# A transformer layer with 32 experts on one core: the router worked out pair by pair inside the output projection, and its overflow tables between the weight splits

## The chip, the core and the metric

The kernel runs on one core of a Trainium2 chip. The number compared is the device time of one execution in microseconds, the median of several runs. Lower is better. The core has TensorE (matmul, PE in the rows, its weight loads PEld), VectorE (DVE), ScalarE (ACT), GpSimd (POOL) and SyncE (SP, which here only issues transfers). Each engine works through its own list of instructions; semaphores order the engines among each other.

## What is computed

One layer over 1024 tokens of width 1024, in fp32. First a token mixer (attention, two convolution branches, gates, an output projection), then a mixture of experts. Each is added to 2^(1/4) times its input and normalised. The change is in the router, which picks for each token the best of eight groups of four experts and in it the best two:

```python
def grouped_moe(x, w_router, b_router, w_up, w_down):
    logits = (xt @ w_router).astype(jnp.float32) + b_router.astype(jnp.float32)
    probs = jax.nn.softmax(logits, axis=-1).reshape(T, N_GROUPS, EXPERTS_PER_GROUP)
    vals, idx = lax.top_k(probs, TOP_K)
    best = jnp.argmax(vals.sum(-1), axis=-1)
    sel_vals = jnp.take_along_axis(vals, best[:, None, None], axis=1)[:, 0]
    gates = sel_vals / jnp.sum(sel_vals, axis=-1, keepdims=True)
...
    def expert_block(args):
        xb, e = args
        a, g = jnp.split(xb @ w_up[e], 2, axis=-1)
        return (jax.nn.silu(g) * a) @ w_down[e]
```

Each token goes to two experts, so 2048 rows are spread over 32 experts, each of which has a 1024x1024 `w_up` and a 512x1024 `w_down`.

## The kernel before

All matmuls of consequence run in three passes: an fp32 operand is split into a high part (ScalarE, a copy that rounds) and a low part (VectorE, the difference), and high x high, high x low and low x high are added up.

**Output projection.** The 1024 tokens are eight tiles of 128. For each tile TensorE multiplies (`project`, eight k steps); VectorE adds the residual (`residual`), normalises to `x1` (`norm6`, with one square root on ScalarE) and splits the input of the tile after next (`split_ms`). After six of the eight k steps of tile t TensorE transposes `x1` of tile t-1 (`route_x`), ScalarE copies it out, and behind tile t the router matmul of tile t-1 follows (`route_mm`). VectorE adds the bias to each tile's logits (`take_logits`). SyncE stores `x1` and fetches expert weights; GpSimd stores the scaled `x1`, on which the experts' results are added up later.

**Routing.** When all eight tiles have logits, VectorE runs one chain over all of them at once, each link waiting for the last: softmax, best two of each group, best group, gates, then (with two matmuls on TensorE against a triangle and a square of ones) the rank of each token in its expert, the blocks, and the operands of sixteen table matmuls. The result is `tok_tab` and `gate_tab`: for each block of 128 rows, which token is in which row and with what gate. Block b < 32 belongs to expert b. Tokens beyond 128 of one expert go to overflow blocks from 32 on, of which there may be up to 16; their number is known only at run time (`last_i`, `tail_i`, `turn_i`, `expert_i`).

**Expert stage.** `expert_step(b)` on TensorE runs twelve items: eight of the `w_up` of block b (s = 0 to 7, each six matmuls of 512 columns) and four of the `w_down` of block b-1 (s = 8 to 11). Between them stand the transposes of the hidden layer (L999) and of the gathered tokens of block b+1 (`transpose_x`, L993). `step(b)` on VectorE makes the low parts in the same order, `e_lo` for each item (L1735), and at its end `hidden(b)` and `split_x(b + 1)`. High and low parts have six places, so VectorE and ScalarE can be at most six items ahead. Raw weights come by transfers of 1 MB, two items each, into a ring of 14 places; `fetch(k)` for k from 14 on waits until transfer k-14 has been split (`e_all`). Places 0 to 11 of the ring can be filled before the stage as their memory comes free, 12 and 13 after the tables. GpSimd gathers the tokens of a block by an indirect transfer and adds the results back by another. Blocks up to 30 are written out, block 31 and any overflow block run in a register loop.

Of the kernel before, what the change touches and what calls it, by code (L numbers as in the profile page):

```python
# [28 lines left out]
FP32 = mybir.dt.float32  # L29
# [7 lines left out]
P = 128  # L37
# [33 lines left out]
RING_KB = (80, 88, 96, 104, 144, 152, 160, 168, 176, 184, 192, 132, 116, 64)  # L71
RRAW = len(RING_KB)
STATIC = NE - 1
ALPHA = 2.0 ** 0.25
# [26 lines left out]
def program(nc, x, w_in, b_forget, conv_w, conv_b, conv_ln_g, conv_ln_b, sc_w,  # L101
# [12 lines left out]
    with ctx:  # L114
# [76 lines left out]
        b_rt = at("b_rt", [P, NE], FP32, 65)  # L191
        logits = at("logits", [P, TT, NE], FP32, 65.125)

        kneg = at("kneg", [P, TT, NG, EPG], FP32, 66.125)
        gneg = at("gneg", [P, TT, NG], FP32, 67.125)
        thr = at("thr", [P, NE, TT - 1], FP32, 67.375)
        tri_b = at("tri_b", [P, P], BF16, 68.25)
        one_b = at("one_b", [P, P], BF16, 68.5)
        biota = at("biota", [P, NB1], FP32, 68.75)
        ones_e = at("ones_e", [P, NE], FP32, 69)  # L200
        tokm = at("tokm", [P, TT], FP32, 69.125)
        iota_p = at("iota_p", [P, P], FP32, 69.5)
# [168 lines left out]
        def _(sp):  # L371
# [102 lines left out]
            sp.dma_start(b_rt[:], b_router.partition_broadcast(P)).then_inc(par6_in, 16)  # L474
# [19 lines left out]
            for t in range(TT):  # L494
# [17 lines left out]
            fetch(13)
            sp.dma_start(lng2[:], ln2_g[0].partition_broadcast(P)).then_inc(par9_in, 16)
            sp.dma_start(lnb2[:], ln2_b[0].partition_broadcast(P)).then_inc(par9_in, 16)
            for k in range(RRAW, item(STATIC, 0) // 2):
                fetch(k)

            last_b = nc.sync.value_load(last_i[0:1, 0:1], min_val=NE - 1, max_val=NBLK - 1)

            def fetch_of(b, s, slot, src):  # L520
                sp.wait_ge(e_all, b * XT + s)
# [1280 lines left out]
```

## Time and profile before

| | us |
|---|---|
| median of three runs | 1707.38 (1706.53 to 1708.38) |
| profiled execution | 1705.15 |
| its span (first to last instruction) | 1703.4 |
| TensorE busy | 1583.9 (93%) |
| VectorE busy | 1166.2 (68%) |
| ScalarE busy | 833.3 (49%) |
| GpSimd busy | 238.0 (14%) |
| transfers | 329.27 MB, mean 193 GB/s |

The span has three stretches: up to 900 us the mixer's branches, then the output projection to 1012, the routing to 1075, and the expert stage with the final normalisation to the end. A share over the whole span says little, since the stretches have different limits: one has to ask in each what the last wait is for. In a timeline row the first number is the start, the second the time from the start of the first to the end of the last of the merged instructions, and the bracket the idle time of the engine ahead of it and what ended it. Busy times of TensorE are modelled at their ends, so starts are the safer figure.

### The profile page before, as it was taken

To read this page: it belongs to the slowest core of one execution; us is meant where nothing else is said; L and a number is where in the kernel's file an instruction comes from. 1 tells how busy PE (TensorE), PEld (TensorE's weight loads), DVE (VectorE), ACT (ScalarE), POOL (GpSimd) and SP (SyncE) were. 2 spreads that over 40 slices of the span, in tenths; PEclk is the share of its full clock that TensorE was granted. 3 is DMA by queue.
4 is the path that set the end of the run, shared out by engine and by line. 5 is a ranking of instruction groups with operands and counts; after the bars stand their busy time and mean duration, and the time that the engine had idled before them with its cause. 6 is when DMAs were issued, how large, how long until landed. Compare 5 with 4: busy or idle time off the path is not lost.

```text
span 1703.4 us, 20254 instructions
## 1 busy us (share of the span) xinstructions
PE 1583.9 (93%) x7646; PEld 1315.7 (77%) x7646; DVE 1166.2 (68%) x1348; ACT 833.3 (49%) x1125; POOL 238.0 (14%) x277
## 2 busy tenths in 40 slices
PE   7999999999999999999998982799999999999990
PEld 6788888888888888887887872588888888877770
DVE  3755868586666665423754548599999999888874
ACT  3113111216555554334311111588888888878765
POOL 0000000202122210000000220022221211222220
PEclk8999999999999999999999995899999999999995
DMA  4144535654234311411733544799999999999965
GB/s 156 40 90 65 124 74 83 80 109 122 75 100 119 94 51 64 147 44 47 242 121 132 197 147 165 288 369 375 378 367 355 362 352 349 356 353 363 341 229 208
DMA packets 156869, 329.27 MB, mean 193 GB/s; under 512 B 15805, under 2 KB 85437, under 8 KB 156776
## 3 DMA queue, kind: packets, MB, share of 16 engines
q1 hardware_dynamic: 140888, 289.70, 52.6%
q0 software_dynamic: 15888, 38.31, 7.4%
q8 instruction: 61, 1.00, 0.2%
q14 instruction: 32, 0.26, 0.0%
HBM read 296.75 MB, written 48.50 MB: 203 GB/s over the span
## 4 chain that ended last, share of the span: by engine, by line
PE 83%; DMA 9%; DVE 4%; ACT 2%; issue 0%; SPq 0%; POOL 0%; POOLq 0%; DVEq 0%; ACTq 0%
PE ps L714 52%; PE ps L986 22%; DMA e_raw<-in_w_up 4%; DMA e_raw<-in_w_down 4%; PE ps L815 2%; PE ps L800 2%; DVE e_lo L1735 2%; PE ps L993 1%; PE ps L953 1%; DMA x_raw<-in_x 1%; ACT zsq L1336 1%; PE ps L999 1%; ACT zsq L1332 0%; PE ps L945 0%; DMA xg<-x_d,tok_i 0%
## 5 line engine op out<-in xcount | busy, mean ns | idle before, releaser
L1735 DVE TENSOR_TENSOR e_lo<-e_raw,e_hi 128x1024 fp32r<-128x1024 f32 x376 | 436.6, 1220 | 43.2 <-ACT e_hi L1274 39.7
L1274 ACT ACTIVATE e_hi<-e_raw 128x1024 fp32r<-128x1024 f32 x376 | 368.6, 1051 | 38.8 <-DMA e_raw<-in_w_down 28.0
L714 PE MATMUL ps<-xt_hi,w_hi 128*128 128x512 f32 x896 | 303.7, 395 | 2.4 <-DVE xt_lo L1368 2.4
L714 PE MATMUL ps<-xt_lo,w_hi 128*128 128x512 f32 x896 | 299.4, 391 | 0.0
L714 PE MATMUL ps<-xt_hi,w_lo 128*128 128x512 f32 x896 | 299.3, 391 | 0.0
L714 PEld LDWEIGHTS ps<-xt_hi,w_lo 128*128 128x128 f32 x896 | 168.7, 188 | 36.0
L714 PEld LDWEIGHTS ps<-xt_hi,w_hi 128*128 128x128 f32 x896 | 168.6, 189 | 35.2 <-DVE xt_lo L1368 2.6
L714 PEld LDWEIGHTS ps<-xt_lo,w_hi 128*128 128x128 f32 x896 | 169.1, 189 | 33.2
L1401 DVE TENSOR_TENSOR w_lo<-w_raw,w_hi 128x512 fp32r<-128x512 f32 x136 | 95.0, 704 | 131.6 <-ACT w_hi L1059 128.2
L1059 ACT ACTIVATE w_hi<-w_raw 128x512 fp32r<-128x512 f32 x136 | 83.6, 628 | 201.1 <-PE ps L714 199.6
L986 PE MATMUL ps<-e_hi,xe_hi 128*128 128x512 f32 x512 | 162.9, 399 | 13.3 <-DVE e_lo L1735 10.9
L986 PE MATMUL ps<-e_hi,xe_lo 128*128 128x512 f32 x512 | 159.2, 392 | 0.0
L986 PE MATMUL ps<-e_lo,xe_hi 128*128 128x512 f32 x512 | 158.9, 392 | 0.0
L1441 DVE SCALAR_TENSOR_TENSOR conv<-upad,cols,conv 128x1024 f32<-128x1024 f32 x120 | 153.9, 1283 | 3.0
L986 PEld LDWEIGHTS ps<-e_hi,xe_hi 128*128 128x128 f32 x512 | 94.0, 190 | 34.4 <-issue 12.9
L986 PEld LDWEIGHTS ps<-e_lo,xe_hi 128*128 128x128 f32 x512 | 96.7, 189 | 20.7
L986 PEld LDWEIGHTS ps<-e_hi,xe_lo 128*128 128x128 f32 x512 | 96.7, 189 | 20.7
L1125 ACT ACTIVATE pt_hi<-ps 128x1024 fp32r<-128x1024 f32 (+3 forms) x64 | 41.7, 651 | 113.5 <-PE ps L800 113.2
L1449 DVE TENSOR_REDUCE rmax<-ps 128x1 f32<-128x1024 f32 (+3 forms) x64 | 48.4, 756 | 67.7 <-PE ps L791 67.7
L986 PE MATMUL ps<-e_hi,ht_hi 128*128 128x512 f32 x256 | 82.2, 402 | 3.3 <-DVE ht_lo L1747 3.2
L680 POOL DMA_INDIRECT z_d<-ye,row_i x32 | 54.4, 1700 | 182.0 <-ACT ye L1294 140.8
L986 PE MATMUL ps<-e_lo,ht_hi 128*128 128x512 f32 x256 | 79.0, 390 | 0.0
(273 smaller groups left out, 2292.3 us busy)
## 6 DMA issues: line engine op xcount, KB each, us to landing
e_raw<-in_w_up SPq DMA_DIRECT2D x128, 1024.0 KB, 21.5
e_raw<-in_w_down SPq DMA_DIRECT2D x64, 1024.0 KB, 21.9
w_raw<-in_w_in SPq DMA_DIRECT2D x64, 256.0 KB, 4.9
w_raw<-in_w_gate SPq DMA_DIRECT2D x48, 256.0 KB, 3.6
gates_d<-gate_t POOLq DMA_DIRECT2D x16, 512.0 KB, 3.6
gate_s<-gates_d SPq DMA_DIRECT2D x16, 512.0 KB, 3.7
qkv_d<-qkv POOLq DMA_DIRECT2D x12, 512.0 KB, 3.9
w_raw<-in_w_branch SPq DMA_DIRECT2D x24, 256.0 KB, 3.7
```

The costliest lines, as they stand in the source:

```text
L680: nc.gpsimd.indirect_dma_start(out=z_d, out_offset=bass.IndirectOffsetOnAxis(ap=row_i[:], axis=0), in_=ye[:], in_offset=None, compute_op=A ...
L714: last = nc.tensor.matmul(o(h, c1 - c0), st(k), mv(k, c0, c1), start=start and k == nk[0] and n == 0, stop=h in stop and k == nk[-1] and n ...
L800: last = nc.tensor.transpose(tiles(4)[:, k, :], prob[n % 2][:, k * P:(k + 1) * P], ident[:])
L815: last = nc.tensor.matmul(o_bank(j), v, p[n % 2][:, k, :], start=k == 0 and s == 0, stop=k == nk - 1 and s == 1)
L986: last = nc.tensor.matmul(ps[:, banks + h, :], st[:, s, :], w[:, s0 % RSPL, h * HALF:(h + 1) * HALF], start=s == 0 and m == 0, stop=s == n ...
L1059: nc.scalar.activation(w_hi[:, c % RING], w_raw[:, c % RING], ACT.Copy).then_inc(hi_ok, 1)
L1125: nc.scalar.activation(pt_hi[n % 2][:, 0:ntiles(r), (r % 2) * P:(r % 2 + 1) * P], tiles(4)[:, 0:ntiles(r), :], ACT.Copy).then_inc(pt_h, 1)
L1274: nc.scalar.activation(e_hi[:, (UPT + s) % RSPL, :], e_raw[r][:, s % 2, :], ACT.Copy).then_inc(e_h, 1)
L1401: nc.vector.tensor_tensor(w_lo[:, c % RING], w_raw[:, c % RING], w_hi[:, c % RING], ALU.subtract).then_inc(lo_ok, 1)
L1441: link(nc.vector.scalar_tensor_tensor(dst, upad[:, j:j + SEQ], col(ROW_CONVW + j, i), dst, ALU.mult, ALU.add))
L1449: nc.vector.tensor_reduce(rmax[:, n % 2:n % 2 + 1], s_bank(n)[:, 0:ntiles(ORDER[n % TT]) * P], AX.X, ALU.max, negate=True).then_inc(max_ok, 1)
L1735: nc.vector.tensor_tensor(e_lo[:, sp_, :], e_raw[raw_slot(b, s)][:, s % 2, :], e_hi[:, sp_, :], ALU.subtract).then_inc(e_all, 1)
```

## The change

- The routing is done for two tiles at a time inside the projection. `select(g)` (choice of group and experts, 25 operations on 8 to 64 elements per partition) stands on VectorE behind tiles 2, 4, 6 and, for the last pair, behind tile 7; `values(g)` (gates) behind 3, 5, 7 and the last; `ranks(g)` behind 4, 5 and the last two. ScalarE takes the exponentials from PSUM, 32 elements per tile, and reloads its function tables between square root and exponential.
- The bias comes by one more matmul per tile instead of `take_logits`. The rank in the expert comes whole from TensorE: a triangle matmul on the pair's choices and a ones matmul on the running sum of the tiles before, in one PSUM bank, with no additions on VectorE.
- The tables of blocks 0 to 31 come from twelve matmuls of the first three pairs (copied out by ScalarE) and four of the last.
- The tables of the overflow blocks are worked out in the expert stage. Parts 0 to 6 stand on VectorE behind blocks 1 to 7, sixteen pieces behind blocks 8 to 23, each with a matmul on TensorE, and the end behind block 25. They have one operand buffer.
- Gathers and scatters of blocks up to 31 are written out and read the tables directly; the loop on GpSimd starts at 32.
- Ring places 9 and 12 change memory. Fetches 0 to 3 and 9 are issued during the last three tiles, 10 and 11 behind the last, 12 behind the landing of the first gather, 13 behind the first overflow matmul.

The core of the diff (routing details of the chain that is removed are left out):

```diff
+            def route_rank(g):
+                pe.wait_ge(r_sel, g + 1)
+                rank = ps[:, 7, 0:GRP * NE]
+                nc.tensor.matmul(rank, tri_b[:], sel_b[:, g * GRP:(g + 1) * GRP, :].rearrange("p t e -> p (t e)"), start=True, stop=False)
+                nc.tensor.matmul(rank, one_b[:], prev_b[:, g * GRP:(g + 1) * GRP, :].rearrange("p t e -> p (t e)"),
+                                 start=False, stop=True).then_inc(r_cnt, 1)
...
+                if t in (4, 6):
+                    project(t, 0, 3)
+                    route_rank(t // 2 - 2)
+                    project(t, 3, SPLIT)
...
+            route_rank(2)
             route_x(TT - 1)
             route_mm(TT - 1)
+            route_table((0, 1, 2), 4 * NE).then_inc(r_tab, 1)
+            pe.wait_ge(tab_copy, 1)
+            route_rank(3)
+            route_table((3,), 6 * NE).then_inc(r_tab, 1)
+
+            def overflow_mm(i):
+                pe.wait_ge(o_vals, i + 1)
+                nc.tensor.matmul(ps[:, 7, 10 * NE:10 * NE + 2 * NOV], by_rank_o[:], vals_o[:].rearrange("p c b -> p (c b)"),
+                                 start=i == 0, stop=i == TOPK * TT - 1).then_inc(o_tab, 1)
...
             transpose_x(0)
+            pe.wait_ge(r_done, 2)
+            nc.tensor.matmul(ps[:, 7, 8 * NE:9 * NE], one_b[:], prev_b[:, TT, :], start=True, stop=True).then_inc(o_tab, 1)
...
             for b in range(1, STATIC):
                 expert_step(b)
+                if O_PIECE < b <= O_PIECE + TOPK * TT:
+                    overflow_mm(b - O_PIECE - 1)
```

```diff
+            sp.wait_ge(rt_mm, TT)
             fetch(11)
-            sp.wait_ge(r_done, 1)
+            sp.wait_ge(r_tab, 2)
+            sp.wait_ge(xg_in, 16)
             fetch(12)
+            sp.wait_ge(o_tab, 1)
             fetch(13)
```

```diff
+                if t == 4:
+                    ranks(0)
+                if t in (2, 4, 6):
+                    select(t // 2 - 1)
+                if t in (3, 5, 7):
+                    values(t // 2 - 1)
+                if t == 5:
+                    ranks(1)
+            ranks(2)
+            select(3)
+            values(3)
+            ranks(3)
...
+            def overflow_piece(i):
+
+                k, t = i // TT, i % TT
+                if i > 0:
+                    dve.wait_ge(o_tab, i + 1)
+                go(V.tensor_scalar(by_rank_o[:], iota_p[:], rmod[:, k, t:t + 1], None, ALU.is_equal))
+                go(V.tensor_scalar(vals_o[:, 0], biota[:], blk_o[:, k, t:t + 1], tokm[:, t:t + 1], ALU.is_equal, ALU.mult))
+                go(V.tensor_scalar(vals_o[:, 1], biota[:], blk_o[:, k, t:t + 1], gates[:, k, t:t + 1], ALU.is_equal, ALU.mult))
+                wait_all()
+                dve.sem_inc(o_vals, 1)
...
             for b in range(1, STATIC):
                 step(b)
+                if 1 <= b <= 7:
+                    overflow(b - 1)
+                if O_PIECE <= b < O_PIECE + TOPK * TT:
+                    overflow_piece(b - O_PIECE)
+                if b == O_PIECE + TOPK * TT + 1:
+                    overflow_tables()
```

`O_PIECE` is 8, `TT` 8, `TOPK` 2, `GRP` 2, `NE` 32, `NOV` 17 and `STATIC` 31.

How instructions stand on TensorE between the last router matmul and the first expert block, before (L945, L953 transposes and router, L970, L971 ranks, L976 tables, L993 gathered tokens, L986 experts):

```order
L945 MATMUL ps<-ident,x_125 128x128 [waits rt_c,x1_ok]
L945 MATMUL ps<-ident,x_125 128x128 x7
L953 MATMUL ps<-w_rt,x1t 128x32 [waits lg_ok,rt_c]
L953 MATMUL ps<-w_rt,x1t 128x32 x7
L970 MATMUL ps<-sel_b,tri_b 128x256 [waits r_const,r_sel]
L971 MATMUL ps<-sel_b,one_b 128x256
L976 MATMUL ps<-vals,by_rank 128x98 [waits r_vals]
L976 MATMUL ps<-vals,by_rank 128x98 x15
L993 MATMUL ps<-ident,xg 128x128 [waits xg_in]
L993 MATMUL ps<-ident,xg 128x128 x7
L986 MATMUL ps<-e_hi,xe_hi 128x512 [waits e_all,xe_l]
```

and now (L991 bias, L993 router, L999 and L1000 ranks, L1008 tables, L1052 gathered tokens, L1078 the counts for the overflow, L1045 experts):

```order
L991 MATMUL ps<-b_rt,one_f 128x32 [waits rt_c]
L993 MATMUL ps<-w_rt,x1t 128x32 x8
L1008 MATMUL ps<-vals,by_rank 128x64 [waits r_vals]
L1008 MATMUL ps<-vals,by_rank 128x64 x11
L999 MATMUL ps<-sel_b,tri_b 128x64 [waits r_sel,tab_copy]
L1000 MATMUL ps<-prev_b,one_b 128x64
L1008 MATMUL ps<-vals,by_rank 128x64 [waits r_vals]
L1008 MATMUL ps<-vals,by_rank 128x64 x3
L1052 MATMUL ps<-ident,xg 128x128 [waits xg_in]
L1052 MATMUL ps<-ident,xg 128x128 x7
L1078 MATMUL ps<-prev_b,one_b 128x32 [waits r_done]
L1045 MATMUL ps<-e_hi,xe_hi 128x512 [waits e_all,xe_l]
```

The wait for `r_vals` of all tiles is now two waits, and only four of the sixteen table matmuls stand behind the last.

VectorE from the end of block 9 to the start of block 10, before:

```order
L1743 TENSOR_TENSOR hid<-ps,sil 128x512 [waits sil_ok]
L1739 TENSOR_TENSOR xe_lo<-ps,xe_hi 128x1024 [waits xe_h]
L1735 TENSOR_TENSOR e_lo<-e_raw_184,e_hi 128x1024 [waits e_h] x2
L1735 TENSOR_TENSOR e_lo<-e_raw_185,e_hi 128x1024 [waits e_h] x2
L1735 TENSOR_TENSOR e_lo<-e_raw_186,e_hi 128x1024 [waits e_h] x2
```

and now:

```order
L1857 TENSOR_TENSOR hid<-ps,sil 128x512 [waits sil_ok]
L1853 TENSOR_TENSOR xe_lo<-ps,xe_hi 128x1024 [waits xe_h]
L1826 TENSOR_SCALAR by_rank_o<-iota_p,rmod 128x128 [waits o_tab]
L1827 TENSOR_SCALAR vals_o<-biota,blk_o,tokm 128x17
L1828 TENSOR_SCALAR vals_o<-biota,blk_o,gates 128x17
L1849 TENSOR_TENSOR e_lo<-e_raw_192,e_hi 128x1024 [waits r_chain,e_h]
L1849 TENSOR_TENSOR e_lo<-e_raw_192,e_hi 128x1024 [waits e_h]
L1849 TENSOR_TENSOR e_lo<-e_raw_193,e_hi 128x1024 [waits e_h] x2
```

Three operations and a wait for TensorE's `o_tab` stand between `xe_lo` and the first `e_lo` of the next block.

TensorE at the end of block 9, now; what raises `o_tab` is L1037:

```order
L1045 MATMUL ps<-e_lo,ht_hi 128x512 x2
L1045 MATMUL ps<-e_hi,ht_lo 128x512 x2
L1037 MATMUL ps<-vals_o,by_rank_o 128x34 [waits o_vals]
L1045 MATMUL ps<-e_hi,xe_hi 128x512 [waits e_all,hid_ok,xe_l]
L1045 MATMUL ps<-e_hi,xe_hi 128x512
L1045 MATMUL ps<-e_lo,xe_hi 128x512 x2
```

It stands behind the last `w_down` item of the block, where before the next block's `e_hi` followed at once.

## Rows read from the trace of the kernel before

**Rows 1.** Stretches: us, TensorE, PEld, VectorE, ScalarE, GpSimd busy, PEclk, DMA, GB/s

```profile
1040.00:1060.00 20.00, 6.06 (x32) 5.90 (x32) 17.02 (x39) 0.00 (x0) 0.94 (x1) 0.56 0.03 2
...
1092.00:1094.00 2.00, 1.98 (x5) 1.63 (x6) 2.00 (x2) 2.00 (x3) 0.36 (x1) 0.50 0.03 6
...
1300.00:1400.00 100.00, 100.00 (x476) 83.29 (x475) 91.34 (x85) 83.59 (x91) 22.11 (x24) 1.00 1.00 359
...
1500.00:1600.00 100.00, 94.45 (x438) 76.17 (x438) 85.42 (x79) 77.35 (x85) 24.47 (x21) 1.00 1.00 361
```

**Rows 2.** Timeline of all engines, from the last projection to the first expert matmul

```profile
1012.17 1.22 DVE L1582 SCALAR_TENSOR_TENSOR y<-x_res,ps 128x1024 f32<-128x1024 f32 x1 [7.67 <-PE ps L714]
...
1018.10 1.97 PE L945 MATMUL ps<-ident,x 128*128 128x128 f32 x8 [4.26 <-DVE x L1593]
...
1021.18 3.62 PE L953 MATMUL ps<-w_rt,x1t 128*128 128x32 f32 x16 [1.11 <-ACT x1t L1249]
...
1032.66 0.23 DVE L1646 TENSOR_TENSOR grp<-grp 128x64 f32<-128x64 f32 x1
...
1036.72 0.17 DVE L1661 TENSOR_TENSOR byt<-byt 128x8 f32<-128x8 f32 x1
...
1047.84 0.57 DVE L1705 TENSOR_TENSOR by_blk<-biota,blk_f 128x392 f32<-128x392 f32 x1
...
1052.78 6.06 PE L976 MATMUL ps<-vals,by_rank 128*128 128x98 f32 x32 [16.50 <-DVEq L1708]
...
1062.95 1.10 POOL L666 DMA_INDIRECT xg<-x_d,tok_i  x1 [0.99 <-POOL tok_i L662]
...
1070.56 1.97 PE L993 MATMUL ps<-ident,xg 128*128 128x128 f32 x8 [11.72 <-DMA xg<-x_d,tok_i]
...
1074.90 1.22 PE L986 MATMUL ps<-e_hi,xe_hi 128*128 128x512 f32 x2 [2.37 <-DVE xe_lo L1739]
```

**Rows 3.** Timeline of VectorE and TensorE in the projection

```profile
944.04 1.22 DVE L1582 SCALAR_TENSOR_TENSOR y<-x_res,ps 128x1024 f32<-128x1024 f32 x1 [5.68 <-PE ps L714]
...
949.83 2.12 DVE L1564 SCALAR_TENSOR_TENSOR ms_lo<-merged,ms_hi 128x512 fp32r<-128x512 f32 x2
...
957.68 1.22 DVE L1582 SCALAR_TENSOR_TENSOR y<-x_res,ps 128x1024 f32<-128x1024 f32 x1 [5.63 <-PE ps L714]
...
930.24 1.86 PE L953 MATMUL ps<-w_rt,x1t 128*128 128x32 f32 x16
```

**Rows 4.** Timeline of a steady expert block

```profile
1249.73 4.62 DVE L1735 TENSOR_TENSOR e_lo<-e_raw,e_hi 128x1024 fp32r<-128x1024 f32 x4
...
1252.99 1.12 ACT L1294 ACTIVATE ye<-ps,gate_tab 128x1024 f32<-128x1024 f32 x1 [0.64 <-PE ps L986]
...
1266.28 1.22 DVE L1739 TENSOR_TENSOR xe_lo<-ps,xe_hi 128x1024 fp32r<-128x1024 f32 x1 [0.60 <-ACT xe_hi L1278]
...
1270.48 0.62 PE L986 MATMUL ps<-e_hi,xe_hi 128*128 128x512 f32 x2
```

**Rows 5.** Timeline of TensorE, transposes of gathered tokens, blocks 22, 23 and 31

```profile
1476.47 1.03 PE L993 MATMUL ps<-ident,xg 128*128 128x128 f32 x8
...
1494.17 1.03 PE L993 MATMUL ps<-ident,xg 128*128 128x128 f32 x8
...
1646.20 1.03 PE L993 MATMUL ps<-ident,xg 128*128 128x128 f32 x8
```

**Rows 6.** Timeline of TensorE after idle times

```profile
1092.02 1.19 PE L986 MATMUL ps<-e_hi,xe_hi 128*128 128x512 f32 x2 [3.59 <-DVE e_lo L1735]
...
1095.35 0.62 PE L986 MATMUL ps<-e_lo,xe_hi 128*128 128x512 f32 x2
...
1656.31 0.72 PE L986 MATMUL ps<-e_hi,ht_hi 128*128 128x512 f32 x2 [3.18 <-DVE ht_lo L1747]
```

**Rows 7.** Timeline of GpSimd, the gather issued at 1089 us

```profile
1089.27 1.01 POOL L666 DMA_INDIRECT xg<-x_d,tok_i  x1 [7.44 <-PE ps L993]
...
1092.69 0.36 POOL L662 COPY tok_i<-tok_tab 128x1 int32<-128x1 int32 x1 [2.41 <-issue]
```

More of the change, by code:

```diff
@@ L70 @@
 RSPL = 6
[L71 removed]
+RING_KB = (80, 88, 96, 104, 144, 152, 160, 168, 176, 116, 192, 132, 184, 64)
+GRP = 2
+NOV = NB1 - NE
 RRAW = len(RING_KB)
 STATIC = NE - 1
+O_PIECE = 8
 ALPHA = 2.0 ** 0.25
@@ L698, in _ @@
             gather(4)
-            with nc.gpsimd.Fori(5, tail + 4) as b:
+            for b in range(5, NE):
+                scatter(b - 3)
+                gather(b)
+            pool.wait_ge(r_done, 3)
+            tail = nc.gpsimd.value_load(tail_i[0:1, 0:1], min_val=NE - 3, max_val=NBLK - 3)
+            with nc.gpsimd.Fori(NE, tail + 4) as b:
                 scatter(b - 3)
@@ L1253, in _, with exponent @@
             split_ms(1)
+            def exponent(g):
+                act.wait_ge(r_max, g + 1)
+                for t in range(GRP):
+                    nc.scalar.activation(e_p[:, t].rearrange("p g e -> p (g e)"), ps[:, 6, t * NE:(t + 1) * NE], ACT.Exp,
+                                         bias=top[:, 0, t:t + 1]).then_inc(r_exp, 1)
             for t in range(TT):
@@ new lines, in ranks @@
+            def ranks(g):
+                ts = slice(g * GRP, (g + 1) * GRP)
+                dve.wait_ge(r_cnt, g + 1)
+                route(V.tensor_tensor(r_tmp[:], flat_oh(ts), both(ps[:, 7, 0:GRP * NE].rearrange("p (t e) -> p t e", e=NE)), ALU.mult))
+                route(V.tensor_reduce(rank_k[:, :, ts], r_tmp[:], AX.X, ALU.add))
+                route(V.tensor_tensor(by_rank[:, g], iota_p[:].unsqueeze(1).unsqueeze(1).to_broadcast([P, TOPK, GRP, P]),
+                                      wide(rank_k[:, :, ts], P), ALU.is_equal))
+                dve.sem_inc(r_vals, 1)
@@ L1624, in _ @@
-            tmax, tsum, trec, v1, v2, vs, vr = (byt[:, j, :] for j in range(7))
-            m1, m2, first, score, ohg, gsc = (grp[:, j] for j in range(6))
-            link(V.tensor_reduce(tmax, logits[:], AX.X, ALU.max))
-            link(V.tensor_tensor(rt_t[:], logits[:], wide(tmax, NE), ALU.subtract))
-            dve.sem_inc(r_exp, 1)
-            dve.wait_ge(r_exp, 2)
-            link(V.tensor_reduce(tsum, prb[:], AX.X, ALU.add))
-            link(V.reciprocal(trec, tsum))
-            link(V.tensor_tensor(prb[:], prb[:], wide(trec, NE), ALU.mult))
@@ L1727, in split_first, with overflow_tables @@
+            def overflow_tables():
+                dve.wait_ge(o_tab, TOPK * TT + 1)
+                tab = ps[:, 7, 10 * NE:10 * NE + 2 * NOV].rearrange("p (c b) -> p c b", c=2)
+                route(V.tensor_scalar(tok_tab[:, NE:NB1], tab[:, 0, :], float(NO_TOK), None, ALU.add))
+                route(V.tensor_copy(gate_tab[:, NE:NB1], tab[:, 1, :]))
+                dve.sem_inc(r_done, 1)
             def split_first(s):
```

385 lines of the change are left out of this document (215 added, 170 removed).

## Prediction, made before the changed kernel ran

> **What bounds the kernel now.** I read four things in this order: the table of stretches, the timeline between the last output projection and the first expert block, the timeline of a steady expert block, and the two places where the rhythm of the blocks changes. From 1300 to 1400 us TensorE is busy all the time and the DMA engines have a share of 1.00 [rows 1]: both are at their limit, so either can set the end. Between 1040 and 1060 us neither does anything much: TensorE 6.06 us, DMA 0.03, VectorE 17.02 [rows 1]. That is the routing, one chain of small VectorE operations. The last projection is taken by VectorE at 1012.17, and the first expert matmul starts at 1074.90 [rows 2]: 62.7 us.
>
> In the expert stage one block costs 17.70 us (transposes L993 at 1476.47 and 1494.17), and so far TensorE waits for nothing. The next eight blocks take from 1494.17 to 1646.20, which is 152.0 us where 8 x 17.70 are 141.6: from there each is late by 1.3 us on average, 10.4 in all [rows 5]. The stretch 1500 to 1600 has the DMA share still at 1.00 and TensorE at 94.45 [rows 1]. So weights run short there: the lead of the 14-slot ring, built before the stage, is used up after some 22 blocks. Before 1494 TensorE sets the pace, after it the DMA stream.
>
> **Part one: the gap.** I follow the new chain from the same point, VectorE taking the last projection.
> - Unchanged: up to the transposes 5.9 us (1012.17 to 1018.10), and to the end of the router matmuls, 1021.18 + 3.62 = 1024.80, 12.6 us [rows 2]. The bias is now one more fp32 matmul; eight took 3.62, so 0.45. Sum 13.1.
> - Row maximum 0.3, two short exponentials on ScalarE 0.7 (its table was loaded ahead, beside the wait for the transposes). Sum 14.1.
> - The rest of `select(3)` up to the first `prev_b`: 24 operations of 8 to 64 elements. Rows of that size are 0.17 (128x8) and 0.23 (128x64) [rows 2]; those issued in pairs without a wait overlap by some 0.08, as four `e_lo` of 1.22 take 4.62 [rows 4]. That is 3.8 of work, and 17 waits of 0.04 add 0.6. Sum 18.5, and 0.1 for the signal.
> - `prev_b` 0.2, `values(3)` 1.6 (seven operations of up to 128 elements at 0.3), `ranks(3)` 1.5 (its 512 elements lie between the 0.57 of 392 elements [rows 2] and the 1.22 of 1024 [rows 4], so 0.7). The rank matmuls on TensorE lie beside `values(3)`. Sum 21.9.
> - Four table matmuls: sixteen took 6.06 [rows 2], so 1.5. The other twelve and ScalarE's copy of their sum lie beside `select(3)`. With `tok_tab` and its signals 0.4. Sum 23.8.
> - GpSimd: no copy of the index and no value load ahead, but 0.99 lay between copy and gather [rows 2]; I keep 1.0. Sum 24.8.
> - The gather. The first one took 1062.95 to 1070.56, 7.6 us [rows 2]; weight fetches 11 to 13 and two LayerNorm rows had been queued just ahead of it; one on a quiet queue was issued at 1089.27 and had landed before 1092.69, under 3.4 [rows 7]. The change holds fetches 12 and 13 back behind the gather, so I take 4.0. Sum 28.8.
> - Transposes, split and first matmul as before, 1074.90 - 1070.56 = 4.3. Sum 33.1.
>
> The four `e_lo` splits (4.6 us) come after the tables and end before the gather lands, so they stay hidden. Against 62.7 the gap shrinks by 29.6.
>
> **Part two: the projection.** A tile has a period of 957.68 - 944.04 = 13.64 us [rows 3], set by TensorE. It gets 0.23 for each bias matmul (sixteen instructions took 1.86 [rows 3]), seven times, and 0.2 for rank matmuls: 1.8. VectorE has 957.68 - 951.95 = 5.7 us free per tile [rows 3]. `select` needs 5.7 with the wait for the exponentials, every second tile; `values` and `ranks`, 3.1, lie mostly in the other tiles. The tile in which both fall (t = 4) makes the next residual late by about 1.5 us. TensorE asks for that `x1` only after six of eight k steps, 8.2 us in, and gets it at 7.6, so I cost it at nothing; without this cover it costs up to 1.5 per pair. Gap and projection together: 1.8 - 29.6 = **-27.8** (bounds -31 with a gather of 2 us and cheaper small operations, -24 with a contended gather).
>
> **Part three: the new wait in the expert loop.** This is where I look hardest. Sixteen pieces of the overflow tables are put behind blocks 8 to 23 on VectorE, and their matmuls behind blocks 9 to 24 on TensorE. Piece i rewrites a buffer that matmul i-1 reads, so it waits for `o_tab`. That matmul stands at the end of TensorE's block b = 8 + i; VectorE is through with the same block when it has split `xe_lo`, which in the steady block is at 1266.28 + 1.14 = 1267.4, while TensorE ends the block at 1270.48 [rows 4]. So VectorE stands still for 3.1 us, and then the first `e_lo` of the next block, which TensorE needs at 1270.48 at the latest, is queued behind it. After TensorE's end, in turn: the 34-column matmul 0.2; the signal 0.2 (block end 1252.79, one period before 1270.48; ScalarE starts `ye` at 1252.99 [rows 4]); the piece, 128 and twice 17 elements, 0.5; its join and signal 0.15; `e_lo` 1.22 [rows 4]; signal and restart of TensorE 0.2. That is 2.45 us, and nothing hides it, since before it VectorE ran ahead by just this wait. It happens for i = 1 to 15: 15 x 2.45 = **+36.8** (bounds 2.1 and 2.9 each: 31.5 and 43.5). ScalarE's splits run on meanwhile; behind the first `e_lo` the others come every 1.14 us and TensorE takes one in about 1.4, so a block has one stop, not more. The seven parts behind blocks 1 to 7 wait for nothing of the kind; the longest (512 elements twice) takes 1.7, less than the 1.9 left, so they cost nothing.
>
> On this the Trainium skill has a sentence (TensorE: Matmul & The Clock Gate, Architectural detail): VectorE and ScalarE take their queue strictly in order. No row of before shows a split overtaking a waiting instruction or failing to. If the splits could pass, part three would be nothing and the first rival below would be the forecast. A second page speaks for a smaller term: by VectorE: DVE Perf Modes, Mode 2x_2P, an fp32 operation on one SBUF tensor handles two elements per cycle, which would make the 128-element comparison some 0.07 cheaper, an estimate from that page, and the sum 1 us lower; no row here shows such a short tensor_scalar, and I stay with the size of the tensor_tensor rows.
>
> **Part four: the DMA stream.** TensorE needs a block of weights every 17.70 us before; DMA delivers one in about 19.0 (152.0 / 8) [rows 5]. With the stops a block takes 20.1, so during 15 blocks DMA catches up by about 1.1 each, 17 us. It starts with less lead, since fetches 12, 13 and the LayerNorm rows come after the first gather, about 5 MB or 14 us; the lead was worth some 28 us (22 blocks at 1.3); blocks 1 to 8 use another 10. It then refills, and the last eight blocks use 10. I find no block in which weights are short any more, so the 10.4 of [rows 5] go, except some 0.4 for entering the register loop: **-10** (bounds -8, -11).
>
> **Sum.** -27.8 + 36.8 - 10 = -1.0. The profiled execution took 1705.15 us for a span of 1703.4, 2.2 below the median of the three runs, 1707.38; I carry the difference to the median: 1706.4. The bounds added up give -10.5 and +12: 1697 to 1719. Less than 0.2% (3.4 us) either way a measurement can't tell from no change.
>
> **Rivals.**
> *The wait isn't there.* If matmul i-1 were done before VectorE asks, TensorE would lose nothing and DMA would set the end as before, only earlier: -27.8, so 1679.6. For it: the page's gap is large. Against it: the order of both queues and the 3.1 us of rows 4. Chance 0.07. It decides at a stop of about 0.7 us; below that DMA is the bound.
> *The clock falls in each stop.* After 3.59 us of idleness the granted clock was 0.50, that is 1.2 GHz, and four pairs of matmuls took 1092.02 to 1095.35, 3.3 us instead of 4 x 0.45 = 1.8; after 3.18 idle a pair took 0.72, so it stayed at 2.4 GHz [rows 1, 6]. A stop of 2.45 is below both, so it speaks against. If it did, 15 x 1.5 = 22: 1729, slower. Chance 0.05.
> *The projection stalls.* If the small operations of `select` take 0.3 instead of 0.2, it needs 8 us; beyond 7.8 (5.7 free, 2.1 of cover) TensorE waits for `x1`, in three tiles, and the last chain grows by 2.5: about +7, so 1713, slower. Chance 0.08.
>
> **How the numbers follow.** The forecast has 0.80. Its own range is 1697 to 1719; inside it I give faster 0.28, within 0.2% 0.38, slower 0.14, since gap and stops nearly cancel. With the rivals: faster 0.35, same 0.38, slower 0.27. The range 1696 to 1719 leaves out the first two rivals and the tails of the forecast, 0.18.
>
> **What would show it.** The gap from the last residual to the first expert matmul should read 33 us. Behind blocks 9 to 23 TensorE should show 15 idle times of 2.2 to 2.5 us, released by VectorE's `e_lo`, and the block period there should be 20.1, with 17.7 before and after. VectorE should wait some 3.2 us fifteen times at `by_rank_o` for TensorE. The last eight blocks should keep 17.7. The forecast is wrong if the period stays at 17.7 in blocks 9 to 23, if the granted clock drops there, or if the last blocks still wait for weights.

## The result, and the profile after

| | before | after |
|---|---|---|
| median, us | 1707.38 (7 runs, 1706.37 to 1708.38) | 1712.53 (7 runs, 1712.22 to 1715.12) |
| profiled execution | 1705.15 | 1712.22 |
| its span | 1703.4 | 1710.6 |

The ratio is 1.0033, with a 95% interval of 1.0022 to 1.0044: the changed kernel is slower, by 5.2 us in the medians and 7.1 in the profiled executions. The forecast was 1706.4, within 0.2% of before; the time lies in its range, but the sign was not the likeliest one.

**The gap** closed nearly as worked out. Timeline of the changed kernel, answering to [rows 2]:

```profile
1014.93 1.22 DVE L1664 SCALAR_TENSOR_TENSOR y<-x_res,ps 128x1024 f32<-128x1024 f32 x1 [2.36 <-PE ps L750]
...
1024.49 3.62 PE L993 MATMUL ps<-w_rt,x1t 128*128 128x32 f32 x16
...
1033.62 0.22 PE L999 MATMUL ps<-sel_b,tri_b 128*128 128x64 bf16 x1 [0.33 <-ACT tab_a L1335]
...
1036.76 1.97 PE L1008 MATMUL ps<-vals,by_rank 128*128 128x64 f32 x8 [2.86 <-DVEq L1757]
...
1040.06 1.56 POOL L696 DMA_INDIRECT xg<-x_d,tok_tab  x1 [13.98 <-issue]
...
1044.85 1.97 PE L1052 MATMUL ps<-ident,xg 128*128 128x128 f32 x8 [6.13 <-DMA xg<-x_d,tok_tab]
...
1049.19 1.22 PE L1045 MATMUL ps<-e_hi,xe_hi 128*128 128x512 f32 x2 [2.35 <-DVE xe_lo L1853]
```

From the last residual to the first expert matmul: 1049.19 - 1014.93 = 34.3 us, where the forecast had 33.1. The running sums agree (router matmuls end at 13.2, forecast 13.1; ranks ready at 21.8, forecast 21.9) up to two places: the eight table records took 1.97 for 1.5, and from the gather to the transposes there were 4.8 us for 4.0.

**The stops** are there, fifteen of them. Views of waits, TensorE and then VectorE, from 1060 to 1660 us (engine, line, what ended the wait, its line; us in total, times, longest):

```profile
PE ps L1045 <- DVE e_lo L1849: 37.3, 16, 3.6
...
DVE by_rank_o L1826 <- PE ps L1037: 50.2, 15, 3.3
```

The sixteenth wait of TensorE, 3.6 us long, stands between blocks 0 and 1 (1066.42); [rows 6] have it before. The second stop, behind block 10 (timeline, all engines):

```profile
1249.12 0.62 PE L1045 MATMUL ps<-e_hi,ht_lo 128*128 128x512 f32 x2
...
1249.58 0.30 PE L1037 MATMUL ps<-vals_o,by_rank_o 128*128 128x34 f32 x2
...
1249.92 0.28 DVE L1826 TENSOR_SCALAR by_rank_o<-iota_p,rmod 128x128 f32<-128x128 f32 x1 [3.35 <-PE ps L1037]
1250.12 0.29 DVE L1827 TENSOR_SCALAR vals_o<-biota,blk_o,tokm 128x17 f32<-128x17 f32 x1
1250.32 0.29 DVE L1828 TENSOR_SCALAR vals_o<-biota,blk_o,gates 128x17 f32<-128x17 f32 x1
1250.76 4.63 DVE L1849 TENSOR_TENSOR e_lo<-e_raw,e_hi 128x1024 fp32r<-128x1024 f32 x4
...
1252.13 0.70 PE L1045 MATMUL ps<-e_hi,xe_hi 128*128 128x512 f32 x2 [2.25 <-DVE e_lo L1849]
```

Read it as a relay: TensorE's small matmul at 1249.58, then VectorE, which had stood still for 3.35 us, then the split, and only then TensorE. From 1249.58, where the next block would have begun, to 1252.13 are 2.55 us, and the first pair of matmuls behind the stop takes 0.70 in place of 0.62.

**The rhythm** shows what a stop costs (timeline of TensorE, transposes of gathered tokens in blocks 9 to 11, then in 24 to 26, then the last two):

```profile
1221.28 1.03 PE L1052 MATMUL ps<-ident,xg 128*128 128x128 f32 x8
...
1243.22 1.03 PE L1052 MATMUL ps<-ident,xg 128*128 128x128 f32 x8
...
1263.61 1.03 PE L1052 MATMUL ps<-ident,xg 128*128 128x128 f32 x8
...
1528.64 1.03 PE L1052 MATMUL ps<-ident,xg 128*128 128x128 f32 x8
...
1546.65 1.03 PE L1052 MATMUL ps<-ident,xg 128*128 128x128 f32 x8
...
1564.38 1.03 PE L1052 MATMUL ps<-ident,xg 128*128 128x128 f32 x8
...
1635.31 1.03 PE L1052 MATMUL ps<-ident,xg 128*128 128x128 f32 x8
...
1653.05 1.03 PE L1052 MATMUL ps<-ident,xg 128*128 128x128 f32 x8
```

A block with a stop takes 20.39 us (1263.61 - 1243.22), one without 17.73, so a stop is 2.66 with its matmul; the last matmul without a stop adds 0.28 (18.01). The first stop block takes 21.94: 1.55 more. The last blocks keep 17.73, where those of [rows 5] were late. The stretches (us, TensorE, PEld, VectorE, ScalarE, GpSimd busy, PEclk, DMA, GB/s):

```profile
1232.00:1234.00 2.00, 2.00 (x7) 1.58 (x6) 2.00 (x3) 0.81 (x1) 0.00 (x0) 0.64 1.07 287
...
1252.00:1254.00 2.00, 1.87 (x8) 1.60 (x9) 2.00 (x2) 0.94 (x2) 1.44 (x1) 1.00 0.51 209
1254.00:1256.00 2.00, 2.00 (x10) 1.65 (x10) 2.00 (x3) 1.70 (x2) 0.00 (x0) 1.00 0.96 258
1300.00:1400.00 100.00, 88.76 (x421) 73.49 (x420) 82.14 (x89) 73.72 (x79) 13.45 (x10) 1.00 0.90 331
...
1600.00:1650.00 50.00, 50.00 (x240) 41.59 (x238) 45.63 (x43) 42.09 (x46) 9.93 (x9) 1.00 0.65 218
```

In 1300 to 1400 TensorE fell from 100 [rows 1] to 88.76 busy and the DMA share from 1.00 to 0.90: neither is at its limit while the stops last. The first line lies behind the first stop (TensorE starts again at 1230.19): granted clock 0.64. The next two lie behind the second (1252.13): 1.00 throughout.

**The account** of the 7.2 us between the spans: gap and projection -25.7 (the first expert matmul starts at 1049.19, before at 1074.90 [rows 2]); stops +41.7 (15 x 2.66, 0.28 for the last matmul, 1.55 for the fallen clock); weights late at the end -10.4; 30 blocks at 17.73 against 17.695, +1.1; the first block and the end, +0.5. Sum +7.2.

### The profile page after: what moved, and what is told of

Read it like the earlier page. It is cut to its first block, busy times and chain, and to the rows that moved or that the text cites. A ratio compares the mean times of both kernels' runs of the same rounds, so it can differ in the third digit from the quotient of the medians.

```text
span 1710.6 us, 20177 instructions
## 1 busy us (share of the span) xinstructions
PE 1594.7 (93%) x7701; PEld 1324.2 (77%) x7701; DVE 1180.2 (69%) x1472; ACT 845.7 (49%) x1140; POOL 201.6 (12%) x219
## 4 chain that ended last, share of the span: by engine, by line
PE 92%; DVE 3%; ACT 2%; DMA 1%; issue 1%; SPq 0%; DVEq 0%; POOLq 0%; ACTq 0%
PE ps L750 51%; PE ps L1045 31%; PE ps L851 2%; PE ps L836 2%; PE ps L1052 2%; DVE e_lo L1849 1%; PE ps L1058 1%; PE ps L993 1%; DMA x_raw<-in_x 1%; ACT zsq L1411 1%; ACT zsq L1407 0%; PE ps L981 0%; DMA z_d<-ye,row_i 0%; PE ps L767 0%; DMA xg<-x_d,tok_tab 0%
## 5 line engine op out<-in xcount | busy, mean ns | idle before, releaser
L1045 PE MATMUL ps<-e_hi,xe_hi 128*128 128x512 f32 x512 | 164.8, 403 | 39.6 <-DVE e_lo L1849 37.3
L1045 PE MATMUL ps<-e_lo,xe_hi 128*128 128x512 f32 x512 | 159.9, 394 | 0.0
L1045 PE MATMUL ps<-e_hi,xe_lo 128*128 128x512 f32 x512 | 159.2, 392 | 0.0
L1045 PEld LDWEIGHTS ps<-e_hi,xe_hi 128*128 128x128 f32 x512 | 93.8, 191 | 58.1 <-issue 38.9
L1045 PEld LDWEIGHTS ps<-e_lo,xe_hi 128*128 128x128 f32 x512 | 97.2, 190 | 21.4
L1045 PEld LDWEIGHTS ps<-e_hi,xe_lo 128*128 128x128 f32 x512 | 97.0, 189 | 21.4
L1189 ACT ACTIVATE pt_hi<-ps 128x1024 fp32r<-128x1024 f32 (+3 forms) x64 | 41.7, 652 | 113.5 <-PE ps L836 113.2
L1045 PE MATMUL ps<-e_hi,ht_hi 128*128 128x512 f32 x256 | 82.6, 404 | 2.2 <-DVE ht_lo L1861 2.2
L1045 PE MATMUL ps<-e_lo,ht_hi 128*128 128x512 f32 x256 | 80.0, 394 | 0.0
L1045 PE MATMUL ps<-e_hi,ht_lo 128*128 128x512 f32 x256 | 79.5, 392 | 0.0
```

The costliest lines, as they stand in the source:

```text
L1045: last = nc.tensor.matmul(ps[:, banks + h, :], st[:, s, :], w[:, s0 % RSPL, h * HALF:(h + 1) * HALF], start=s == 0 and m == 0, stop=s == n ...
L1189: nc.scalar.activation(pt_hi[n % 2][:, 0:ntiles(r), (r % 2) * P:(r % 2 + 1) * P], tiles(4)[:, 0:ntiles(r), :], ACT.Copy).then_inc(pt_h, 1)
```

## The experiments

Theory A: each stop lies one to one on TensorE's path, and without stops the DMA stream sets the end. Theory B: the loss is elsewhere. All times are medians; the kernel before was run beside them, at 1707.53, 1707.66 and 1707.41 in the three batches.

**1. Two operand buffers.**

```diff
-                if i > 0:
-                    dve.wait_ge(o_tab, i + 1)
-                go(V.tensor_scalar(by_rank_o[:], iota_p[:], rmod[:, k, t:t + 1], None, ALU.is_equal))
+                if i > 1:
+                    dve.wait_ge(o_tab, i)
+                go(V.tensor_scalar(by_rank_o[i % 2][:], iota_p[:], rmod[:, k, t:t + 1], None, ALU.is_equal))
```

> The overflow pieces get a second operand buffer, so piece i waits for matmul i-2 instead of i-1; nothing else differs from the changed kernel. Theory A (VectorE's wait for the matmul at the block's end is the loss): the 15 idle times of 2.25 us behind blocks 9 to 23 go, the block period stays at 17.7 until weights run short, then it is 19.0; the DMA stream sets the end, which is about 26 us ahead of the kernel before: 1682 us, between 1676 and 1689. Theory B (the loss is the added work itself, three operations and a matmul per block on engines that were full): the period in blocks 9 to 23 stays above 18.3 and the time at 1700 or more.

(`vals_o` is doubled in the same way, and the matmuls take the buffers in turn.) Measured 1685.23, ratio 0.9875 [0.9858, 0.9891]: theory A. A second buffer for the operands of the piece is worth 27 us. The wait of VectorE at the piece is gone from the view of waits, and TensorE's is down to

```profile
PE ps L1045 <- DVE e_lo L1849: 11.9, 11, 3.6
```

The blocks with pieces take 17.97. From 1473.39 on they are late again (1492.18, 18.8 later; the last at 1626.85): (1626.85 - 1473.39) / 8 = 19.2. The shortage of weights that the stops had hidden is back: behind 1473.39 TensorE again waits for splits, and ScalarE, which splits ahead of VectorE, for weights (24.0 us in 11 waits for `w_down` from 1475 to 1650 us).

**2. The matmul ahead of the block.**

```diff
-                expert_step(b)
                 if O_PIECE < b <= O_PIECE + TOPK * TT:
                     overflow_mm(b - O_PIECE - 1)
+                expert_step(b)
```

> One buffer as in the changed kernel, but the overflow matmul of a block is issued ahead of the block's items instead of behind them. Theory A: the wait is met long before VectorE comes to it, so the time is that of the run with two buffers within 3 us. Rival (what counts is that one buffer is shared, wherever the matmul stands): no change against the changed kernel, 1712.

Measured 1684.91, ratio 0.9869 [0.9853, 0.9886]. The same gain with the one buffer kept and nothing but the order of two calls changed: theory A. So it was not the work of the pieces, and one buffer does no harm by itself: it cost what it did because the matmul that frees it stood at the end of the block in TensorE's list.

**3. No pieces at all.**

```diff
-                if O_PIECE < b <= O_PIECE + TOPK * TT:
-                    overflow_mm(b - O_PIECE - 1)
...
-                if O_PIECE <= b < O_PIECE + TOPK * TT:
-                    overflow_piece(b - O_PIECE)
```

> The sixteen overflow pieces, their matmuls and the reading of their sum are left out (the tables of blocks from 32 on are filled with 'no token'; parts 0 to 6 stay). Theory A: within 2 us of the run with two buffers, since 0.7 us of VectorE per block is covered. Theory B: at least 8 us faster than the run with two buffers.

Measured 1684.97, ratio 0.9867 [0.9851, 0.9884]. Without pieces TensorE saves 16 x 0.28 = 4.5 us and the end doesn't move: the shortage begins earlier, at 1451.81, and the end is the same.

```profile
1434.12 1.03 PE L1052 MATMUL ps<-ident,xg 128*128 128x128 f32 x8
...
1451.81 1.03 PE L1052 MATMUL ps<-ident,xg 128*128 128x128 f32 x8
...
1470.76 1.03 PE L1052 MATMUL ps<-ident,xg 128*128 128x128 f32 x8
```

17.69, then 18.95. Three kernels with different work on TensorE end within 0.4 us of each other, again as theory A has it: the DMA stream sets that end.

**4. Fetch 12 not held back.**

```diff
             sp.wait_ge(r_tab, 2)
-            sp.wait_ge(xg_in, 16)
             fetch(12)
```

> The changed kernel, but weight fetch 12 doesn't wait for the landing of the first gather, only for the tables. Theory A (with the stops TensorE sets the end of the stage): nothing is gained by an earlier stream, and the first gather lands 0 to 3 us later beside the fetch, so 1712 to 1716. Theory C (the DMA stream sets the end and starts too late in the changed kernel): 3 us faster, 1709.

Measured 1714.47, ratio 1.0043 [1.0026, 1.0060]: inside theory A's 1712 to 1716, and theory C (1709) is out. The profiled execution is 2.1 us above that of the changed kernel, and 1.5 of it is the clock, which fell in two stops here (blocks of 22.02 and 21.84 us) and in one there. From gather to transposes there are 4.65 us (1040.26 to 1044.91), not more than the 4.8 with the transfer held back, though the DMA share from 1040 to 1042 us is 0.75 here and 0.00 in the changed kernel. So the 0.8 us by which the gather was mis-sized is no contention.

**5. A longer piece.**

```diff
+                if i > 0:
+                    for j in range(4):
+                        go(V.tensor_scalar(extra_o[j][:], iota_p[:], rmod[:, k, t:t + 1], None, ALU.is_equal))
                 go(V.tensor_scalar(by_rank_o[:], iota_p[:], rmod[:, k, t:t + 1], None, ALU.is_equal))
```

> Four more comparisons of 128x128 (into buffers of their own) ahead of the first operation of pieces 1 to 15, behind the wait. In the changed kernel the three operations of a piece start 0.20 us apart, so each stop grows by 0.8 us. Theory A (the stop of VectorE lies one to one on TensorE's path): 15 x 0.8 = +12, so about 1724.5, block period 21.2 in the blocks with stops, each idle time of TensorE 3.0 to 3.1 us. If the granted clock falls after an idle time of 3.05 us in every block, as it did after one of the fifteen of 2.25, each stop costs another 1.5 us and it is 1745 (theory A2). Theory B (the pieces are hidden beside TensorE's work and only the wait costs): 1712.5, unchanged.

Measured 1755.72 (1749.0 to 1761.1), ratio 1.0281 [1.0247, 1.0314], beyond both figures of theory A. Two stops, timeline of TensorE:

```profile
1275.83 0.70 PE L1046 MATMUL ps<-e_hi,xe_hi 128*128 128x512 f32 x2 [3.03 <-DVE e_lo L1853]
...
1276.37 0.64 PE L1046 MATMUL ps<-e_lo,xe_hi 128*128 128x512 f32 x2
...
1276.82 1.04 PE L1046 MATMUL ps<-e_hi,xe_lo 128*128 128x512 f32 x2
...
1366.44 1.19 PE L1046 MATMUL ps<-e_hi,xe_hi 128*128 128x512 f32 x2 [3.03 <-DVE e_lo L1853]
1367.43 1.05 PE L1046 MATMUL ps<-e_lo,xe_hi 128*128 128x512 f32 x2
```

The idle time is 3.03 in all fifteen, as expected. Two blocks take 21.14 us, which is 17.70 + 3.44: the stop alone, grown by the 0.8. The other thirteen are longer: three 22.7, ten 23.9. There the granted clock was 0.50 for a while, 1.6 or 2.8 us lost each time. Theory A gives the length of each stop to a tenth of a microsecond, theory B is out, and the clock is a second price which depends on more than the length of one idle time.

**6. Half the stops.**

```diff
-                if i > 1:
-                    dve.wait_ge(o_tab, i)
+                if i > 1:
+                    dve.wait_ge(o_tab, i if i % 2 else i + 1)
```

(against experiment 1)

> Two buffers as in the kernel with two of them, but every second piece still waits for the matmul of the piece just before it: 7 stops in place of 15. Theory A (TensorE's chain, a sum of stops, sets the end while it is later than the DMA stream's end of about 1685): 1712.5 - 8 x 2.65 = 1691.3, or 1689.8 if the fallen clock was in one of those left out; 7 idle times of 2.2 to 2.3 us released by e_lo; the last blocks at 17.7 to 18 with little shortage of weights. Theory B (gains and losses are shared out between TensorE and DMA, so half the stops give half the gain): (1712.5 + 1685.2) / 2 = 1699.

Measured 1695.68 (1691.9 to 1698.8), ratio 0.9921 [0.9902, 0.9940]. Between the two figures. Blocks (timeline of TensorE):

```profile
1240.60 1.03 PE L1052 MATMUL ps<-ident,xg 128*128 128x128 f32 x8
...
1262.53 1.03 PE L1052 MATMUL ps<-ident,xg 128*128 128x128 f32 x8
...
1280.49 1.03 PE L1052 MATMUL ps<-ident,xg 128*128 128x128 f32 x8
...
1300.84 1.03 PE L1052 MATMUL ps<-ident,xg 128*128 128x128 f32 x8
```

21.93, 17.96, 20.35. The last blocks take 17.69, so weights are not short any more, as theory A has it and theory B has not. My 1691.3 left out that the eight blocks without a stop still have their matmul (8 x 0.28 = 2.2), and the clock fell in four of the seven stops, the first, third, fifth and seventh, not in one at most (3 x 1.55 = 4.7). 1691.3 + 2.2 + 4.7 = 1698.2, and the profiled execution took 1698.8: theory A, with terms that were completed afterwards. The time alone would fit theory B's 1699 as well; the blocks decide. The two lower runs, 1691.9 and 1693.2, fit fewer falls: their mean granted clock was 0.972 and 0.971, that of the two higher ones 0.968, and without any fall the sum is 1691.9. The granted clock behind the stops at 1249.48 and 1289.37, both 2.25 us long:

```profile
1251.00:1253.00 2.00, 2.00 (x6) 1.57 (x5) 2.00 (x3) 0.93 (x1) 0.00 (x0) 0.50 0.75 275
...
1291.00:1293.00 2.00, 2.00 (x10) 1.65 (x10) 2.00 (x3) 1.61 (x2) 0.00 (x0) 1.00 0.89 242
```

**7. Two buffers and earlier transfers.**

```diff
             fetch(11)
+            sp.wait_ge(x1_out, 16 * TT)
+            sp.wait_ge(x1s_ok, TT)
+            sp.dma_start(lng2[:], ln2_g[0].partition_broadcast(P)).then_inc(par9_in, 16)
+            sp.dma_start(lnb2[:], ln2_b[0].partition_broadcast(P)).then_inc(par9_in, 16)
             sp.wait_ge(r_tab, 2)
-            sp.wait_ge(xg_in, 16)
             fetch(12)
```

> Two buffers (no stops), and in addition the two LayerNorm rows of the last stage are loaded right behind fetch 11, and fetch 12 no longer waits for the first gather, so that 2 MB move in the stretch of about 10 us in which the DMA engines stood idle beside the routing (1032 to 1042). Theory A (without stops the DMA stream sets the end, so what it is spared before the expert stage comes off the end): 2 MB at 390 GB/s are 5.4 us, so 1685.2 - 5.4 = 1680 (1678 to 1682). Theory B (TensorE sets the end without stops): 1685, unchanged. Theory C (the first gather is delayed by the fetch that now stands ahead of it): 1682 to 1687, gather to first transposes over 6 us in place of 4.8.

Measured 1683.82, ratio 0.9858 [0.9841, 0.9874]: 1.4 us better than experiment 1 at most, not 5.4, and their runs overlap (1683.1 to 1685.0 here, 1684.6 to 1687.8 there). Theory A in this form is wrong. Stretches of experiment 1:

```profile
1030.00:1050.00 20.00, 8.34 (x36) 7.35 (x36) 12.92 (x35) 6.92 (x8) 2.58 (x2) 0.50 0.40 140
1060.00:1100.00 40.00, 36.40 (x170) 30.02 (x169) 33.53 (x33) 29.99 (x34) 4.57 (x4) 0.96 0.89 323
```

and of this kernel:

```profile
1030.00:1050.00 20.00, 8.39 (x35) 7.31 (x35) 13.06 (x33) 6.92 (x8) 2.58 (x2) 0.50 0.56 203
1060.00:1100.00 40.00, 36.40 (x170) 30.00 (x169) 34.00 (x34) 30.53 (x34) 5.12 (x4) 0.96 0.80 287
```

What the DMA engines did before 1050, 0.16 x 20 = 3.2 us of work, they lacked from 1060 to 1100, 0.09 x 40 = 3.6. With all 14 places of the ring full, the next transfer waits for a place: between 1060 and 1100 us SyncE's queue waits twelve times for a split, 37.6 us in all, and 37.5 in experiment 1. The lead is capped by the ring, so filling it sooner gives almost nothing. Theory C is out too: from gather to transposes there are 4.7 us (1039.17 to 1043.89).

**8. No bias matmul.**

```diff
-                nc.tensor.matmul(lg, one_f[:], b_rt[:], start=True, stop=False)
...
-                    last = nc.tensor.matmul(lg, x1t[:, k, :], w_rt[:, k, :], start=False, stop=k == KT - 1)
+                    last = nc.tensor.matmul(lg, x1t[:, k, :], w_rt[:, k, :], start=k == 0, stop=k == KT - 1)
```

> The bias of the router's logits is left out (so the fp32 matmul of one row per tile is gone); all else as in the changed kernel. Theory A (the tile of the projection grew from 13.64 to 14.24 us by this matmul alone, two passes of 0.29 us): the residuals come 13.65 us apart again except around the tile in which VectorE is late, the last one 3.5 to 4 us earlier than 1014.93, and the end some 4 us earlier (1708.5) since nothing behind hides it. Theory B (the growth is from the rank matmuls and a slower pace of the transposes): the last residual at most 1 us earlier.

It leaves out the bias. One run, 1710.26. Residuals, timeline of VectorE, of the changed kernel:

```profile
943.66 1.22 DVE L1664 SCALAR_TENSOR_TENSOR y<-x_res,ps 128x1024 f32<-128x1024 f32 x1 [6.23 <-PE ps L750]
...
957.90 1.22 DVE L1664 SCALAR_TENSOR_TENSOR y<-x_res,ps 128x1024 f32<-128x1024 f32 x1 [0.81 <-PE ps L750]
```

and without the bias matmul:

```profile
941.66 1.22 DVE L1663 SCALAR_TENSOR_TENSOR y<-x_res,ps 128x1024 f32<-128x1024 f32 x1 [5.69 <-PE ps L750]
...
955.36 1.22 DVE L1663 SCALAR_TENSOR_TENSOR y<-x_res,ps 128x1024 f32<-128x1024 f32 x1 [0.29 <-PE ps L750]
...
1010.26 1.22 DVE L1663 SCALAR_TENSOR_TENSOR y<-x_res,ps 128x1024 f32<-128x1024 f32 x1 [1.82 <-PE ps L750]
```

14.24 us a tile against 13.70, and the last residual at 1010.26 for 1014.93. Of these 4.67 us, 1.47 stand already at the first residual (916.25 for 917.72), where no bias matmul has run yet; 3.20 come between the first and the last, six tiles of 0.53, a little less than the 3.5 to 4 of theory A. That is most of the growth: from first to last residual there are 93.54 us before, 94.01 here and 97.21 in the changed kernel. The end came only 2.0 us earlier in the span: here the clock fell in three stops, not one, which takes 3.1 back.

**9. Two buffers, and the bias on VectorE.** In `select`, one addition of 64 elements takes the place of the eight matmuls; maximum and exponentials read its result.

```diff
-                nc.tensor.matmul(lg, one_f[:], b_rt[:], start=True, stop=False)
...
+                route(V.tensor_tensor(lgb[:], ps[:, 6, 0:GRP * NE].rearrange("p (t e) -> p t e", e=NE),
+                                      b_rt[:].unsqueeze(1).to_broadcast([P, GRP, NE]), ALU.add))
```

> The kernel with two buffers (no stops), and the router's bias is added by one VectorE operation of 64 elements per pair of tiles in place of the eight fp32 matmuls of one row. Per tile TensorE is spared 0.58 us (two passes of 0.29), 4.6 in all; VectorE gets 0.2 more in the last chain. Theory A (everything behind the projection, the DMA stream too, moves with it, since the slots of the ring come free only as the expert stage takes them): 1685.2 - 4.4 = 1681 (1679.5 to 1682.5). Theory B (the DMA stream sets the end and its transfers are not moved by an earlier start of TensorE): 1685, unchanged.

Measured 1679.72 (1678.7 to 1681.5), ratio 0.9838 [0.9824, 0.9851], inside theory A's 1679.5 to 1682.5; theory B is out. The gain is 5.5 us where theory A had 4.4, and the first expert matmul starts only 3.1 earlier than in experiment 1 (1045.78 for 1048.84); where the rest comes from stays open, apart from a first block that took 17.23 for 18.05. The addition costs 0.26 in the last chain (1024.49 to the next operation at 1024.75). This is the fastest kernel of the study, 32.8 us below the changed kernel and 27.7 below the one before.

**10. All of it together**, experiment 9 with the transfers of experiment 7.

> As the one before, and the two LayerNorm rows and fetch 12 are moved ahead of the first gather, as in the kernel that loaded them early, which brought 1.4 us in place of 5.4: there the DMA engines had been busier from 1020 to 1060 (0.73 of the time in place of 0.63) but idler from 1060 to 1100 (0.80 in place of 0.89), since the 14 slots were full. Theory A (the ring of 14 slots caps the lead, so only some 1.4 us of it arrive): 1681 - 1.4 = 1679.5. Theory B (the gain of 5.4 us comes in full once TensorE starts earlier): 1675.5.

Measured 1680.90 (1679.9 to 1683.0), ratio 0.9843 [0.9830, 0.9857]: no gain over experiment 9, and theory B (1675.5) is out. The cap stands, and the 1.4 us of experiment 7 may have been chance.

## Why the prediction was wrong

- **Part three, the stops: right in mechanism, too small by 4.9 us.** This is the step that decided the sign. Forecast 15 x 2.45 = 36.8, measured 41.7: 15 x 0.21 = 3.1 more for the stops themselves, 0.28 for the sixteenth matmul and 1.55 for a fallen clock. In each stop the piece is 0.2 longer: three operations of 0.29, started 0.20 apart, take 0.69, where I had 0.5, and the two on 17 elements take as long as the one on 128. The first pair of matmuls behind the stop adds 0.1 (0.70 for 0.62), and the signals came out 0.1 shorter. Experiments 1, 2 and 5 show that the stop is a chain through the place of the matmul in TensorE's list, one to one on the path. The sentence of the Trainium skill (TensorE: Matmul & The Clock Gate, Architectural detail) that VectorE works off its queue strictly in order agrees with this trace: in the stop shown above VectorE stood still for 3.35 us, and no split passed the waiting piece.
- **The clock rival was dismissed by a wrong argument.** I wrote that a stop of 2.45 is below the 3.18 that had left the clock at 2.4 GHz [rows 6], so it couldn't fall. It fell in one of 15 stops of 2.25 us here, in two of 15 in experiment 4, three of 15 in experiment 8, four of 7 in experiment 6. The price per fall, 1.5, was right (1.55). One row in which it did not fall was no bound.
- **Part two, the projection: too small by 1.9 us, of which luck took back 0.9.** Forecast +1.8, measured +2.76 at the last residual; from the first residual to the last it is +3.67 (97.21 for 93.54). The bias matmul was priced by router matmuls of the same columns, 0.23 for two records; it costs a tile 0.54 (14.24 - 13.70, experiment 8), and tiles grew by 0.60 in all (from 13.64 [rows 3]). That less came of it is due to a first residual 0.9 earlier (917.72 for 918.63), ahead of all that the change does there: over the eleven kernels with the change it stands anywhere from 916.25 to 918.09. That the tile in which VectorE is late (14.95) costs nothing was right: the next one takes 13.51, and the two together are 28.46 = 2 x 14.23. The third rival's stall is not there either: the view of TensorE's waits from 905 to 1020 us is empty.
- **Part one, the gap: too small by 1.2 us**, 34.3 for 33.1, from the table matmuls (+0.5) and the gather (+0.8). The gather's issuing instruction takes 1.56 us where that of [rows 7] took 1.01, which may be 0.5 of the 0.8; the rest stays open. Contention is excluded: the DMA share was 0.00 from 1040 to 1042, and fetch 12 beside it in experiment 4 changed nothing.
- **Part four, the DMA stream: right**, -10.4 for -10. One figure in it is wrong without effect: fetches 12 and 13 (1 MB each) and the two LayerNorm rows (0.5 MB each) are 3 MB, not 5, so some 8 us of lead and not 14. Experiments 1 to 3 show its other side: take the stops away, and this shortage returns and sets the end at 1685. The first rival had said that (1679.6, "DMA would set the end as before, only earlier"); it was 5 us too good, since it took the whole gain of the gap as carried to the end. In experiment 1 the first expert matmul starts 26.1 us earlier than before (1048.84 for 1074.90) and the span ends 20.3 earlier (1683.1 for 1703.4). Why 6 us get lost is not shown: experiment 7 excludes that it is transfers which start too late, and in experiment 9 a start 3.1 us earlier moved the end by more than that.
- **The sum.** -1.0 forecast against +7.1 between profiled executions: 2.1 from parts one and two, 4.9 from the stops, 1.1 from blocks of 17.73 for 17.70. This last is hardly an effect of the change: with the same blocks experiments 1, 3, 5, 6, 8 and 10 show 17.69, experiments 2, 4, 7 and 9 show 17.73. In the medians the miss is 6.1 and not 8.1, since the profiled execution lay 2.2 below its median before and 0.3 below it now. The two large terms were each good to 13%, but they nearly cancel, and 13% of 41.7 is more than the 3.4 us within which the forecast saw no change. The largest one was priced by the sizes of other operations and leaned on a clock that never falls, so 0.27 for slower was low.

## What to carry over

When one engine refills a buffer that another engine reads, ask where in the reader's list the read stands: at the start of the next block (experiment 2) it cost its own 0.3 us, at the end of this one the whole relay of 2.66, 15 times. Price such a relay from the end of the reader's last instruction, by single small operations at what the smallest of them take, and add a chance of the clock for each idle time. Moving transfers ahead of a stage that is fed by a ring counts only as far as the ring's places are not full yet.

## What the runs showed of the hardware

- The granted clock fell to 0.50 behind idle times of 2.25 us in 10 of 52 stops of four kernels and not in the others, in the same program and rhythm; behind 3.03 us it fell in 13 of 15. The loss per fall was 1.55 us, in ten of those thirteen 2.8. The Trainium skill (TensorE: Matmul & The Clock Gate, HAM oscillation — how this bites in real kernels) gives as its abstract rule a length of idle gap that a kernel should not exceed; these rows do not bear it out as a safe bound, since 2.25 us, which is shorter, suffices now and then. Which stops are hit stays open.
- An fp32 matmul with one row of weights (1x128 by 1x32) has two records of 0.29 us, hardly longer than those with 128 rows and the same columns (0.28), and yet it lengthened a tile by 0.54, where two of the others are 0.23 (sixteen in 1.86). The starts show where: 0.1 ahead of it, 0.33 from its start to that of the router matmuls, 0.1 in these.
- VectorE's comparison with one or two per-partition scalars took 0.29 us on 17 elements as on 128; started one after the other without a wait they were 0.20 apart.
- From the issue of an indirect gather of 128 rows of 4 KB to the first transposes there were 4.65 to 4.98 us in the eleven kernels with the change, whether the DMA engines stood idle beside it or not.
